# Sums of squares over features: two accumulations on GpSimd in place of eight products with ones on TensorE, and constant rows set slot by slot

**Profile.** How to read it: one execution, slowest core, us unless ns; L and a number is a source line. 1 busy time by engine, 2 the same in 40 slices (tenths; PEclk the granted TensorE clock), 3 DMA queues, 4 the chain that set the end, 5 groups by cost and what they waited for, 6 DMA issues and landing times. The chain is left out here.

```text
span 2921.1 us, 40294 instructions
## 1 busy us (share of the span) xinstructions
PE 2730.2 (93%) x15003; PEld 2392.9 (82%) x15003; DVE 2395.6 (82%) x4253; ACT 1270.7 (44%) x2539; POOL 1384.3 (47%) x909
## 2 busy tenths in 40 slices
PE   7999699989989996999999999995999999999996
PEld 6777466449989996999999999994888888888885
DVE  3284787238988889999999999984999999999987
ACT  4244333113322232888888888862222222222222
POOL 1011210004326674656666666652566666666663
PEclk9999799989999998999999999997999999999998
DMA  4110100323217776999999999998999999999996
GB/s 120 36 40 18 58 1 1 94 72 98 69 59 245 245 244 243 369 381 388 372 386 353 399 365 388 394 386 291 362 369 375 379 375 376 388 376 373 378 368 211
DMA packets 332099, 762.67 MB, mean 261 GB/s; under 512 B 23216, under 2 KB 158384, under 8 KB 329344
## 3 DMA queue, kind: packets, MB, share of 16 engines
q0 software_dynamic: 111104, 403.02, 37.1%
q1 hardware_dynamic: 219872, 353.41, 34.2%
q10 hardware_dynamic: 928, 3.67, 0.3%
HBM read 667.73 MB, written 92.27 MB: 260 GB/s over the span
## 5 line engine op out<-in xcount | busy, mean ns | idle before, releaser
L1552 PE MATMUL expert_pre<-h2T,uT_hi 128*128 128x320 f32 x4096 | 674.5, 313 | 56.7 <-DVE uT_lo L1741 46.6
L1867 POOL DMA_INDIRECT v_rows<-in_peer_v,row_numbers x336 | 542.2, 1614 | 372.2 <-DVE y_rest L1932 221.7
L1650 POOL DMA_INDIRECT u_rows<-in_peer_u,row_numbers x384 | 536.2, 1396 | 312.5 <-DVE row_weights L1671 258.9
L1552 PEld LDWEIGHTS expert_pre<-h2T,uT_hi 128*128 128x128 f32 x4096 | 615.9, 190 | 63.3 <-DVE uT_lo L1741 53.2
L1671 DVE CUSTOM_DVE_ANT_0 u_rows<-u_rows,h_rows_kept 128x1024 f32<-128x1024 f32 x384 | 478.7, 1265 | 73.5 <-DMA u_rows<-in_peer_u,row_numbers 73.1
L1966 PE MATMUL expert_out<-v_hi,w_hi 128*128 128x512 f32 x1280 | 500.7, 391 | 34.8 <-DVE y_rest L1924 19.6
L1966 PE MATMUL expert_out<-v_lo,w_hi 128*128 128x512 f32 x1280 | 499.8, 390 | 0.0
L1966 PE MATMUL expert_out<-v_hi,w_lo 128*128 128x512 f32 x1280 | 499.5, 390 | 0.0
L1932 DVE SCALAR_TENSOR_TENSOR y_rest<-v_rows,row_weights,y_rest 128x1024 f32<-128x1024 f32 x256 | 327.4, 1280 | 25.3 <-DMA v_rows<-in_peer_v,row_numbers 24.6
L1552 PE MATMUL expert_pre<-h2T,uT_lo 128*128 128x320 f32 x2048 | 343.3, 309 | 0.0
L1552 PEld LDWEIGHTS expert_pre<-h2T,uT_lo 128*128 128x128 f32 x2048 | 313.0, 189 | 0.0
(11 more groups left out here) (317 smaller groups left out, 4455.3 us busy)
## 6 DMA issues: line engine op xcount, KB each, us to landing
u_chunk<-in_peer_u_turned SPq DMA_DIRECT2D x128, 512.0 KB, 7.7
pick_memory<-in_peer_v SPq DMA_DIRECT2D x128, 512.0 KB, 9.4
acts_dram<-expert_acts SPq DMA_DIRECT2D x128, 320.0 KB, 5.5
gates_dram<-pick_memory SPq DMA_DIRECT2D x20, 2048.0 KB, 11.1
pick_memory<-acts_dram SPq DMA_DIRECT2D x128, 320.0 KB, 10.3
pick_memory<-gates_dram SPq DMA_DIRECT2D x32, 1280.0 KB, 17.8
wq_tile<-in_peer_wq SPq DMA_DIRECT2D x32, 512.0 KB, 4.0
w_in_columns<-in_w_in SPq DMA_DIRECT2D x20, 512.0 KB, 4.0
```

The lines of the kernel that those rows point to most:

```text
L1552: last = nc.tensor.matmul(pre[:, (2 * c + half) % 4, 0:WIDTH], part[:, c % 2, k], m.h2T[:, t, k, HALVES[half]], start=n == 0, stop=n == le ...
L1650: pool.indirect_dma_start(rows[:, k % RING], None, table, bass.IndirectOffsetOnAxis(ap=m.row_of[:, f, slot:slot + 1], axis=0)).then_inc(fe ...
L1867: pool.indirect_dma_start(rows[:, k % ROW_RING], None, d.peer_v, bass.IndirectOffsetOnAxis(ap=m.row_of[:, f, slot:slot + 1], axis=0)).then ...
```

**Old kernel.**

| what | us |
|---|---|
| time before, median of 3 (lowest to highest) | 2923.48 (2920.71 to 2927.77) |
| the profiled execution: its own time / its span | 2923.21 / 2921.1 |
| TensorE busy in the span | 2730.2 (93%) |
| VectorE busy in the span | 2395.6 (82%) |
| ScalarE busy in the span | 1270.7 (44%) |
| GpSimd busy in the span | 1384.3 (47%) |

**Task.**

```python
y_lru = rg_lru(xr, ...) * jax.nn.gelu(gr)                    # (1, 1024, 512)
log_f = jax.nn.log_sigmoid(fl + fox_bf)
y_fox = forgetting_attention(q, k, v, log_f)                 # 8 heads of 64, causal
y_mix = concatenate([rms_norm(y_lru, gn_lru_g), rms_norm(y_fox, gn_fox_g)], axis=-1)
x = x + y_mix @ w_out
x = x + peer(rms_norm(x, norm2_g), ...)                      # most of the time, not touched
```

**Modification.** VectorE sets the constant rows of slot 0 alone; GpSimd sets those of the other two slots after its copies for the first head, and copies heads two ahead. GpSimd accumulates the chunks' squares, four of the first group and three of the second; three groups of products with ones remain: the first group's sum, the sum of the second group's first three chunks, and its last chunk. Two small tiles move into the memory of the last slot.

```diff
-        f_hi, f_lo = sb("forget_hi", [FH, S], F32R), sb("forget_lo", [FH, S], F32R)
+        squares_sum = sb("squares_summed", [P, 2, S])
+        f_hi, f_lo = q_both[0:FH, SLOTS - 1], k_twice[0:FH, SLOTS - 1]
...
-                 5: [("fox", 1)], 7: [("fox", 2)]}
+                 5: [("fox", 1)], 6: [("fox", 2)]}
...
+                def set_later_rows():
+                    later_slots = slice(1, SLOTS)
+                    step(pool.memset(k_more[64:P, later_slots].bitcast(F32), 0.0))
+                    step(pool.memset(k_more[MAX_ROWS, later_slots].bitcast(F32), 1.0))
+                    step(pool.memset(q_more[64:P, later_slots].bitcast(F32), 0.0))
+                    step(pool.memset(m.square_sums[:], 0.0))
...
+                def add_squares(kind, c):
+                    n, total = nth[kind, c], squares_sum[:, int(kind == "fox")]
+                    pool.wait_ge(squared, n + 1)
+                    if c == 0:
+                        made = pool.tensor_copy(total, squares[:, n % 2])
+                    else:
+                        made = pool.tensor_tensor(total, total, squares[:, n % 2], ALU.add)
+                    made.then_inc(squares_added, 1)
+                    pool.wait_ge(squares_added, n + 1)
+
+                copy(0)
+                set_later_rows()
+                copy(1)
+                copy(2)
                 for h in range(FH):
-                    copy(h)
+                    if 3 <= h + 2 < FH:
+                        copy(h + 2)
+                    for kind, c in after.get(h, []):
+                        add_squares(kind, c)
...
-                            pe.wait_ge(f_kept, 2 * SLOTS)
+                            pe.wait_ge(f_kept, 2)
...
+                        if i == TURN_AT and h == FH - 1:
+                            pe.wait_ge(squares_added, nth["fox", PAIRS - 2] + 1)
+                            square_sums(squares_sum[:, 1], NT)
                     weigh(h, ST - 1)
-                    for kind, c in after.get(h, []):
-                        square_sums(kind, c)
-                square_sums("fox", PAIRS - 1)
+                    if h == FH - 3:
+                        pe.wait_ge(squares_added, nth["lru", CT - 1] + 1)
+                        square_sums(squares_sum[:, 0], 0)
+                pe.wait_ge(squared, SUMS)
+                square_sums(squares[:, (SUMS - 1) % 2], 2 * NT)
...
                 high(0)
-                keep_forget()
+                act.wait_ge(rows_set, 3)
+                keep_forget([0])
                 high(1)
+                act.wait_ge(masked, ROWS_LATER)
+                keep_forget(range(1, SLOTS))
                 high(2)
...
-                v.memset(k_more[64:P].bitcast(F32), 0.0).then_inc(rows_set, 1)
-                v.memset(q_more[64:P].bitcast(F32), 0.0).then_inc(rows_set, 1)
-                dve.wait_ge(rows_set, 2)
-                v.memset(k_more[MAX_ROWS].bitcast(F32), 1.0).then_inc(rows_set, 1)
+                v.memset(k_more[64:P, 0].bitcast(F32), 0.0).then_inc(rows_set, 1)
+                v.memset(q_more[64:P, 0].bitcast(F32), 0.0).then_inc(rows_set, 1)
+                dve.wait_ge(rows_set, 1)
+                v.memset(k_more[MAX_ROWS, 0].bitcast(F32), 1.0).then_inc(rows_set, 1)
...
-            m.square_sums = sb(groups, "square_sums", [P, 2, NT, CT])
+            m.square_sums = sb(groups, "square_sums", [P, 2, NT, 2])
```

More of the change, by code:

```diff
@@ L540, in attend @@
     TURN_AT, FINISH_AT = 8, 0
+    CONSTANTS, ROWS_LATER = 14, 17
     SUMS = 2 * CT
@@ L578, in attend @@
         fox_done, inverse_done = sem("fox_done"), sem("inverse_done")
-        squared, sums_made, sums_read = sem("squared"), sem("square_sums_made"), sem("square_sums_read")
+        squared, squares_added = sem("squared"), sem("squares_added")
+        sums_made, sums_read = sem("square_sums_made"), sem("square_sums_read")
         gained = sem("gained")
@@ L646, in place_forget, with square_sums @@
                                          ).then_inc(f_placed, 1)
[L648 to L652, removed]
+                def square_sums(of, at):
                     for t in range(NT):
-                        last = nc.tensor.matmul(sums[:, t:t + 1], squares[:, n % 2, t * P:(t + 1) * P],
+                        last = nc.tensor.matmul(sums[:, at + t:at + t + 1], of[:, t * P:(t + 1) * P],
                                                 m.ones_col[:], start=True, stop=True)
@@ L723, in _ @@
                 place_forget()
-                pe.wait_ge(masked, 14)
+                pe.wait_ge(masked, CONSTANTS)
                 for i in range(ST):
@@ L745, in _, with keep_forget @@
                 A = nc.scalar.activation
-                def keep_forget():
-                    act.wait_ge(rows_set, 3)
+                def keep_forget(slots):
                     for half, cols in enumerate(halves(2)):
                         act.wait_ge(f_placed, half + 1)
-                        for slot in range(SLOTS):
+                        for slot in slots:
                             A(k_more[F_ROWS, slot, cols], mixed[F_ROWS, half], ACT.Copy).then_inc(f_kept, 1)
@@ L766, in square @@
                     if n >= 2:
-                        act.wait_ge(sums_made, n - 1)
+                        act.wait_ge(squares_added, n - 1)
                     A(squares[:, n % 2], foxT[:, c] if kind == "fox" else m.gateT[:, c], ACT.Square).then_inc(squared, 1)
[L770 to L773, removed]
                 def exp(h, i):
@@ L796, in _ @@
                                 square(kind, c)
[L797 to L801, removed]
+                        if h == FH - 2 and i == 1:
+                            act.wait_ge(sums_made, 1)
+                            act.wait_ge(masked, ROWS_LATER + 1)
+                            A(m.square_sums[:, 0, :, 0], sums[:, 0:NT], ACT.Copy).then_inc(sums_read, 1)
                 square("fox", PAIRS - 1)
-                read_sums("fox", PAIRS - 1)
+                act.wait_ge(sums_made, 3)
+                A(m.square_sums[:, 1].rearrange("p t a -> p a t"),
+                  sums[:, NT:3 * NT].rearrange("p (a t) -> p a t", a=2), ACT.Copy).then_inc(sums_read, 1)
             @block.vector
@@ L883, in _ @@
                 place_tops(0)
+                dve.wait_ge(masked, ROWS_LATER)
                 low(1)
```

**Predicted.** TensorE was taken to set the attention stage's pace, with its savings coming off the total: 5.2 + 7.4 + 3.6 - 1.0 = 15.2 us off 2923.5 gives 2908.3 us, range 2901 to 2917.

**Outcome.** The edit saved 0.55% of the run time.

The kernel takes 2909.14 us (median of 9 runs, 2899.36 to 2919.1) against 2924.86 for the kernel before in the same comparison: 15.7 us less. The ratio is 0.9945, 95% interval 0.9926 to 0.9964, so it is faster, by 0.4 to 0.7%. The profiled execution took 2911.12 us, its span 2909.3.

The account below looks back on a forecast made before the run.

Parts of the forecast that it names:

- Opening: Attention stage's start: VectorE's three memsets before TensorE's first logits set one slot instead of three, 3 x 1.75 = 5.2 us off.
- Sums: Between attention heads: of six groups of 16 matmuls, 1.84 us each, 6 - 2 = 4 leave TensorE's path, 7.4 us off.
- Clock: TensorE after the first group and over the next 138 us: half the granted clock's 7.2 us loss returns, 3.6 us off.
- VectorE closer to binding: Attention heads: shorter heads bring VectorE closer to setting the pace, taking 1 us off the gain.
- The way to a slower kernel: Attention stage: GpSimd's seven passes hold VectorE up 16.9 us, it binds, no clock returns: 2927.8 us; chance of slower 0.04.

**Why the prediction was right.**

The kernel is faster because TensorE, which sets the pace of the attention stage (from VectorE's first instruction in it to the first output product), lost groups of products with ones that stood between heads, and because its first logits start earlier. The stage went from 213.85 to 198.61 us, 15.24 less; the prediction's sum was 15.2, and the median of the whole kernel fell by 15.7, to 2909.14 us where 2908.3 was forecast. With the sums' part alone the stage took 202.96 us, so 10.89 of the 15.24 are the sums' and the clock's. The mechanism was right in its three larger terms; that the total came out to the tenth is luck, as the terms show, whose errors cancel:

- **Opening, forecast 5.2 us.** The first logits come 11.16 us after the stage's start in place of 17.14: 5.98 us. The fills went from 2.62 to 0.91 us each, and the gaps before the second and third from 0.59 and 0.70 to 0.16 and 0.27 us, which the forecast had left out. But the first head then took 35.98 us in place of 34.98. GpSimd's copies for the third head now lie beside VectorE's small steps between row maxima and key logits, and one of these takes 0.88 us in place of 0.17; the key logits start 0.34 us later after the row logits (13.75 against 13.41), and the granted clock, which had risen in between and fell again while TensorE waited, reached 1.00 some 5.8 us into the key logits in place of 4.4 (worked out from windows of 2 us), so that 1.4 us more ran at half clock, an estimated 0.7 us. Whether the copies are also what made the clock rise later is not shown: of the seven profiles (the kernels before and after and five variants) it reached 1.00 some 5.3 to 5.9 us into the key logits in the four with a step held up by a copy, and 3.8 to 4.4 in the three without. With these copies moved later and all else as after the change, the steps took 0.16 to 0.17 us and the first head 34.67. So the opening's net gain was 5.0 us, 5.98 less 1.00 (4.35 when measured on top of the sums' part). With the opening's part alone the first head lost 2.19 us and there was one fall of the clock more, and the stage of its profile gained only 1.72.
- **Sums, forecast 7.4 us for four groups.** Five groups between heads went and one came into the last head. Each costs 1.77 us: five put back, of data that nothing waits for, made heads longer by 1.76 to 1.78 us where the clock did not fall. The one in the last head made it 1.72 longer. Net 5 x 1.77 - 1.72 = 7.1 us.
- **Clock, forecast 3.6 us, half of the loss that the rows showed.** The falls after heads 1, 3, 4 and 5 went and one after head 6 came. Heads 2 to 6 became 13.62 us shorter in all, 8.85 of it the groups; the other 4.8 us are the falls that went. The new one made head 7 1.64 us longer. Net 3.1 us. By the windows each of the four falls cost 1.7 us of full clock, and 1.2 us of time came back for each: the half that was a guess came out near, and how many falls an execution has varies. That the groups bring the falls next to a head's end is shown: with five put back there, two of the five brought a fall, and with five put behind the ninth tile of key logits inside heads there was none; over all profiles it was 15 of 22 between heads, 0 of 10 within, and 0 of 27 heads' ends without a group.
- **VectorE closer to binding, forecast a loss of 1.0 us.** This step was wrong. Each removed group gave back 1.77 of its own 1.84 us, and in the waits of TensorE below nothing in the later heads waits for VectorE. A loss of 1.0 us came that was not forecast, in the first head: key logits that start 0.34 us later, with a small VectorE step held up beside a copy, and for the rest the clock's later rise. It is by chance that the loss that came was as large as the one that did not.
- **The way to a slower kernel, 16.9 us of GpSimd's passes holding VectorE up,** did not happen. The passes take 11.9 + 2.1 = 14.0 us.

TensorE's waits over the stage after the change (line, releaser: us in total, times, longest):

```profile
PE logits L698 <- POOL q_hi_and_rows L641: 6.4, 1, 6.4
PE mixed_values L742 <- ACT probs_T L804: 6.0, 12, 0.9
PE square_sums_ps L677 <- ACT squares_T L795: 5.3, 1, 5.3
PE logits L709 <- DVE row_tops_hi_lo L872: 2.2, 1, 2.2
PE logits_T L722 <- DVEq L884: 1.4, 1, 1.4
...
```

Both waits for VectorE happen once, in the first head. Groups of VectorE and of GpSimd's passes in the stage after the change (busy us, mean ns | idle before), then VectorE's of before:

```profile
L891 DVE RECIPROCAL inverse_totals<-mixed_values 64x512 f32<-64x512 f32 x16 | 53.7, 3355 | 10.7 <-PE mixed_values L742 10.3
L860 DVE TENSOR_REDUCE row_tops<-logits 128x1 f32<-128x512 f32 (+2 forms) x96 | 48.9, 553 | 20.1 <-PE logits L703 17.6 <-PE logits L700 1.7
...
L651 POOL TENSOR_TENSOR squares_summed<-squares_summed,squares_T 128x1024 f32<-128x1024 f32 x5 | 11.9, 2382 | 19.9 <-ACT squares_T L795 19.6
...
L649 POOL COPY squares_summed<-squares_T 128x1024 f32<-128x1024 f32 x2 | 2.1, 1036 | 9.8 <-ACT squares_T L795 9.8
```

```profile
L865 DVE RECIPROCAL inverse_totals<-mixed_values 64x512 f32<-64x512 f32 x16 | 53.7, 3355 | 9.1 <-PE mixed_values L719 8.7
L834 DVE TENSOR_REDUCE row_tops<-logits 128x1 f32<-128x512 f32 (+2 forms) x96 | 48.9, 553 | 30.6 <-PE logits L680 28.0 <-PE logits L677 1.7
```

The passes left VectorE's two long groups at 3355 and 553 ns, and its two groups that subtract one tile from another over 1024 elements at 1226 and 1218 ns (1219 and 1308 before). VectorE still waits for logits 20.1 us, 10 less than before: its spare time shrank, and none of it was missed.

What stays open is which groups between heads bring a fall of the clock: in the seven profiles, of the kernels before and after and of five variants, 15 of 22 did, and the profiles do not show why not all.

**What to carry to other kernels.**

On the engine that sets the pace, look for small work that another engine could accumulate, and price it by its duration and by the granted clock of the windows behind it. If some of it must stay, put it in the middle of a dense stretch rather than between two of them. After moving work to GpSimd, look for short VectorE steps on the critical path that start while one of its copies runs. Where a change is worth less than the scatter of the rest, compare the stage and not the total.

**What was not expected of the hardware.**

- The same 16 matmuls of 1.84 us were followed by a fall of the granted clock to 0.50, the lower of its two levels of 1.2 and 2.4 GHz, in 15 of 22 places between heads and in none of 10 places within a head. Before a fall TensorE had no long idle time: its longest wait in these heads was 0.9 us, and it had run narrow tiles, a group with one moving column per matmul, and the start of the next head. The Trainium skill, "TensorE: Matmul & The Clock Gate", section "What's actually happening", says that the gate goes by "how busy the PE has been recently", and lists an idle stretch as what brings the lower level; the trace agrees that the clock follows what TensorE did, but here it fell without such a stretch.
- A VectorE step with two inputs on 8 elements took 0.88 us beside a GpSimd copy of 1.05 us, in place of 0.17. With a single input one took 0.17 us where it began 0.02 us before the copy, but 0.98 us in the kernel with five groups put back between heads, where it began 0.07 us after one. The Trainium skill, "SBUF — State Buffer", section "Who interferes with whom", says that an instruction of VectorE with two SBUF inputs contends with one of GpSimd that reads SBUF, and that a `tensor_reduce` never does; the trace agrees, in the step of 0.88 us and in the reductions' unchanged 553 ns; the 0.98 us show that a step with one input can be held up as well.
